# Hybrid attention layer on eight cores: key chunks projected in token order, first loads and reciprocals moved

## What was changed

Key chunks are projected with `xsT` read in the order of tokens (a moving operand whose columns are 128 elements apart in the innermost step), so their whole chain is in that order; cosines and sines are held in both orders, `kp16` and GpSimd's copies are gone, and NCH falls from 5 to 4. The first loads are spread over three queues: x tiles 0 and 1 from SyncE, the identity, the gain and tiles 2 and 3 from ScalarE, the first weights from GpSimd without waiting for x. ScalarE scales the last 8 of the 26 half blocks of weights, VectorE keeps two of the first four transposed tiles. The load of `w_out` is cut into eight and issued with groups 8 to 15. Mixer B's reciprocals and divisions stand one job later.

```diff
+NHV = 2 * WCOLS.index(C_GA)          # 18: half blocks 18 to 25 are scaled by ScalarE
-NXT, NCH, NSO, NSG, NPJ, NWS, NKP = 4, 5, 6, 4, 4, 4, 2
+NXT, NCH, NSO, NSG, NPJ, NWS = 4, 4, 6, 4, 4, 4
-        def project_fm(n, g, col):
+        def project_fm(n, g, col, keys=False):
+            order = (lambda t: t.rearrange("p (r a j) -> p j a r", r=NR, a=NA)) if keys else (lambda t: t)
...
-                i = e.matmul(pj(g)[:], lhsT=w16[:, dc, col:col + 128], rhs=xsT[n % 2][:, dc, :],
+                i = e.matmul(pj(g)[:], lhsT=w16[:, dc, col:col + 128], rhs=order(xsT[n % 2][:, dc, :]),
...
     def scalar(e):   # project
+        def scale_weights(h):
+            c0 = WCOLS[h // 2]
+            e.wait_ge(d_ws[h % NWS], 16 * (h // NWS + 1))
+            for x in range(4):
+                dc = 4 * (h % 2) + x
+                i = e.activation(out=w16[:, dc, c0:c0 + 256], in_=wst[h % NWS][:, x, :], func=AF.Identity,
+                                 scale=gain_sb[:, dc:dc + 1])
+            i.then_inc(s_wa, 1)
+        e.dma_start(out=ident_sb[:], in_=T["ident"]).then_inc(d_const, 16)
+        e.dma_start(out=gain_sb[:], in_=T["gain_pc"]).then_inc(d_const, 16)
+        for k in (2, 3):
+            load_x_tile(e, k)
...
+                if n == 0 and i >= 9:
+                    scale_weights(NHV + i - 9)
+            elif kind == "vb" and n == 0:
+                scale_weights(NHV + 4 + i)
     def gpsimd(e):   # project
-        e.wait_ge(d_xt[1], 64)
         for h in range(10):
+            if h == 2:
+                e.wait_ge(d_xt[1], 64)
             load_weights(h)
...
-            for x in range(k - 4, k + 1) if i == NQK - 1 else (k - 4,):
-                if i >= 4 and not is_q(x):
-                    to_token_order(x)
     def sync(e, load_first_pair):
-        for k in range(4):
+        for k in range(2):
             load_x(k)
...
     def scalar(e):   # attend
-            g = ended(k, 1)
+            g = ended(k, 2)
             if g is not None and GROUPS_OUT[g].kind == "tok" and GROUPS_OUT[g].c >= 4:
                 reciprocal(g)
     def vector(e):   # attend
-            g = ended(k, 2)
+            g = ended(k, 3)
             if g is not None and GROUPS_OUT[g].kind == "tok" and GROUPS_OUT[g].c >= 4:
                 divide(g)
     def gpsimd(e):   # attend
-        P["stored"](e, NTB)
-        e.wait_ge(P["s_pj"], NG * NTB)
-        e.dma_start(out=wo16[:], in_=T["w_out"].rearrange("(c p) e -> p c e", p=128)).then_inc(d_wo, 16)
         for G in GROUPS_OUT:
...
+            if f == 8:
+                P["stored"](e, NTB)
+                e.wait_ge(P["s_pj"], NG * NTB)
+            if 8 <= f < 16:
+                e.dma_start(out=wo16[:, f - 8, :], in_=wo_view[:, f - 8, :]).then_inc(d_wo, 16)
```

More of the change, by code:

```diff
@@ L36 @@
 WCOLS = [512, 0, 1792, 256, 1280, 2048, 1536, 2304, 2560, 768, 1024, 2816, 3072]
-NHW = 2 * len(WCOLS)
+NHV = 2 * WCOLS.index(C_GA)
 def wblock(col):
@@ L70, in build_nc @@
     sinks_rep = dt("sinks_rep", [128, 4], F32, "ExternalInput")
-    cosT = dt("cosT", [128, S], F32, "ExternalInput")
-    sinT = dt("sinT", [128, S], F32, "ExternalInput")
+    cosT = dt("cosT", [2, 128, S], F32, "ExternalInput")
+    sinT = dt("sinT", [2, 128, S], F32, "ExternalInput")
     masks = dt("masks", [NMASK, 128, 2, 512], BF16, "ExternalInput")
@@ L157, in projection_buffers @@
         xsT=[sb(f"xsT{i}", [128, 8, TB], BF16) for i in range(2)],
-        cosb=[sb(f"cosb{i}", [128, TB], F32) for i in range(2)], sinb=[sb(f"sinb{i}", [128, TB], F32) for i in range(2)],
+        cosb=[sb(f"cosb{i}", [128, 2, TB], F32) for i in range(2)], sinb=[sb(f"sinb{i}", [128, 2, TB], F32) for i in range(2)],
         sq16=[sb(f"sq16_{i}", [128, TB], BF16) for i in range(NCH)],
@@ L163, in projection_buffers @@
         o16=[sb(f"o16_{i}", [128, TB], BF16) for i in range(NSO)],
-        kp16=[sb(f"kp16_{i}", [128, TB], BF16) for i in range(NKP)],
         g16=[sb(f"g16_{i}", [128, TB], BF16) for i in range(NSG)],
@@ L175, in project @@
     cosb, sinb, sq16, qc16, rinv, ta, tb, tc = (B[n] for n in ("cosb", "sinb", "sq16", "qc16", "rinv", "ta", "tb", "tc"))
-    o16, kp16, g16, vst, vast = (B[n] for n in ("o16", "kp16", "g16", "vst", "vast"))
+    o16, g16, vst, vast = (B[n] for n in ("o16", "g16", "vst", "vast"))
     tr_ps, pj_ps, ms_ps, rot_ps, va_ps = (B[n] for n in ("tr_ps", "pj_ps", "ms_ps", "rot_ps", "va_ps"))
@@ L181, in project @@
     d_const = sem("d_const")
-    d_o16, d_kp, d_g16, d_vst = sems("d_o16", NSO), sems("d_kp", NKP), sems("d_g16", NSG), sems("d_vst", 2)
+    d_o16, d_g16, d_vst = sems("d_o16", NSO), sems("d_g16", NSG), sems("d_vst", 2)
     d_vast, d_xsT = sem("d_vast"), sems("d_xsT", 2)
-    s_w = sem("s_w")
+    s_w, s_wa = sem("s_w"), sem("s_wa")
     s_ss, s_ln, s_rs, s_xs16 = sem("s_ss"), sem("s_lnss"), sem("s_rstd"), sem("s_xs16")
@@ L189, in project @@
     s_sq, s_qc, s_lnv, s_rinv = sem("s_sq"), sem("s_qc"), sem("s_lnv"), sem("s_rinv")
-    s_ta, s_tb, s_tc, s_o16, s_kp = sem("s_ta"), sem("s_tb"), sem("s_tc"), sem("s_o16"), sem("s_kp")
+    s_ta, s_tb, s_tc, s_o16 = sem("s_ta"), sem("s_tb"), sem("s_tc"), sem("s_o16")
     s_g16, s_vb, s_va = sem("s_g16"), sem("s_vb"), sem("s_va")
@@ L196, in chain @@
         return n * NQK + i
-    is_q = lambda k: QK[k % NQK][2] == "q"
-    qs_of_slot = lambda k: sum(is_q(x) for x in range(k % NSO, k + 1, NSO))
-    ks_upto = lambda k: sum(not is_q(x) for x in range(k + 1))
     def wait_o16_free(e, k):
         if k >= NSO:
[L206 to L209, removed]
+            e.wait_ge(d_o16[k % NSO], 16 * (k // NSO))
     def wait_pj_free(e, g):
@@ L231, in wait_xsT, with load_x_tile, wait_scaled @@
             e.wait_ge(d_xsT[n % 2], 64 * ((n + 1) // 2))
+    def load_x_tile(e, k):
+        xv = T["x"].rearrange("(n j a r) d -> n r a j d", j=NJJ, a=NA, r=NR)
+        for a in range(NA):
+            e.dma_start(out=xt[k % NXT][32 * a:32 * a + 32, :], in_=xv[k // 4][k % 4][a]).then_inc(d_xt[k % NXT], 16)
+    def wait_scaled(e, h):
+        if h < NHV:
+            e.wait_ge(s_w, h + 1)
+        else:
+            e.wait_ge(s_wa, h - NHV + 1)
     def stored(e, n):
         for s in range(NSO):
-            e.wait_ge(d_o16[s], 16 * sum(is_q(k) for k in range(s, n * NQK, NSO)))
-        for s in range(NKP):
-            e.wait_ge(d_kp[s], 16 * len(range(s, ks_upto(n * NQK - 1), NKP)))
+            e.wait_ge(d_o16[s], 16 * len(range(s, n * NQK, NSO)))
         for s in range(NSG):
@@ L249, in project_fm @@
             if n == 0:
-                e.wait_ge(s_w, 2 * wblock(col) + 2)
+                wait_scaled(e, 2 * wblock(col) + 1)
             for dc in range(8):
-                i = e.matmul(pj(g)[:], lhsT=w16[:, dc, col:col + 128], rhs=xsT[n % 2][:, dc, :],
+                i = e.matmul(pj(g)[:], lhsT=w16[:, dc, col:col + 128], rhs=order(xsT[n % 2][:, dc, :]),
                              start=(dc == 0), stop=(dc == 7))
@@ L268, in project_vb @@
             if n == 0:
-                e.wait_ge(s_w, 2 * wblock(C_VB + 256) + 2)
+                wait_scaled(e, 2 * wblock(C_VB + 256) + 1)
             for dc in range(8):
@@ L291, in tensor @@
             if kind == "qk":
-                project_fm(n, g, QK[i][0])
+                project_fm(n, g, QK[i][0], QK[i][2] == "k")
             elif kind == "vb":
@@ L361, in scalar @@
             rms(j, j + 1)
-            if j >= 1:
-                keep_turned(j - 1)
-        keep_turned(3)
+        for j in (2, 3):
+            keep_turned(j)
         for g, (n, kind, i) in enumerate(GROUPS):
@@ L417, in rotate_cos @@
                 e.wait_ge(s_tc, k - NCH + 1)
-            e.scalar_tensor_tensor(out=ta[cs][:], in0=pj(g)[:], scalar=gv[:, gc:gc + 1], in1=cosb[n % 2][:],
+            e.scalar_tensor_tensor(out=ta[cs][:], in0=pj(g)[:], scalar=gv[:, gc:gc + 1], in1=cosb[n % 2][:, int(QK[i][2] == "k"), :],
                                    op0=ALU.mult, op1=ALU.mult).then_inc(s_ta, 1)
@@ L425, in rotate_sin @@
                 e.wait_ge(s_tc, k - NCH + 1)
-            e.tensor_tensor(out=tb[k % NCH][:], in0=rot_ps[:], in1=sinb[n % 2][:], op=ALU.mult).then_inc(s_tb, 1)
+            e.tensor_tensor(out=tb[k % NCH][:], in0=rot_ps[:], in1=sinb[n % 2][:, int(QK[i][2] == "k"), :], op=ALU.mult).then_inc(s_tb, 1)
         def normalise(n, i):
@@ L447, in copy_va, with keep_turned @@
             e.tensor_copy(out=vast[:], in_=va_ps[:]).then_inc(s_va, 1)
-        for j in range(4):
-            scale_x(j)
+        def keep_turned(j):
+            e.wait_ge(s_tr, j + 1)
+            e.tensor_copy(out=xsT[0][:, :, j * 128:(j + 1) * 128], in_=tr_ps[j][:]).then_inc(s_x0, 1)
+        scale_x(0)
+        scale_x(1)
+        keep_turned(0)
+        scale_x(2)
+        keep_turned(1)
+        scale_x(3)
         for h in range(4):
             scale_weights(h)
-        weights_at = {0: (4, 5), 1: (6, 7), 3: (8, 9), 5: (10, 11), 6: (12, 13), 8: (14, 15), 9: (16, 17), 10: (18, 19),
-                      11: (20, 21), 12: (22, 23)}
```

(55 more changed lines are left out.)

## The program it belongs to

```python
hdn  = rmsnorm(x, norm_gain)                       # x: 8 x 4096 x 1024, float32
proj = einsum("bsd,de->bse", hdn, w_in)            # w_in: 1024 x 3328
q_a, k_a, v_a, g_a, q_b, k_b, v_b, g_b = split(proj)
q, k = rope(rmsnorm(q, gain_q), pos), rope(rmsnorm(k, gain_k), pos)   # per head of 64, both mixers
o_a = banded_attention(q_a, k_a, v_a, 127, sinks) * silu(g_a)         # 8 query heads on 2 key heads
o_b = dilated_attention(q_b, k_b, v_b) * silu(g_b)   # (window, dilation) = (128,1), (512,4), (2048,16),
                                                     # merged by their softmax denominators
out = x + concat(o_a, o_b) @ w_out                   # w_out: 1024 x 1024
```

## The kernel as it stood

| | before |
|---|---|
| time, median of 3 runs | 1065.67 us (1063.89 to 1071.2) |
| profiled execution: its time / span of the slowest core | 1070.03 us / 1068.5 us |
| spans of the eight cores | 1045.6 to 1068.5 us |
| busy: PE, PEld, DVE, ACT, POOL | 829.0, 446.6, 696.2, 636.7, 359.3 us |
| 0 to 107 us: PE, DVE busy, granted clock 0.97 and 0.87 | 57.0, 78.9 us |
| 470 to 960 us: PE, ACT busy | 354.4, 340.8 us |
| granted TensorE clock, 600 to 900 us | 0.81 |
| DMA `MTs<-Mx` on the chain that ended last | 5% |

### Its profile

The page is one execution under the profiler, slowest core; times in us unless marked ns, Lnnn a source line. Parts: engine busy times, 40 slices in busy tenths (PEclk is TensorE's granted clock), DMA queues, the critical chain, the costliest instruction groups (busy, mean ns, idle before and its releaser), DMA issues.

```text
span 1068.5 us, 23645 instructions; the slowest of 8 cores (1045.6 to 1068.5 us)
## 1 busy us (share of the span) xinstructions
PE 829.0 (78%) x7456; PEld 446.6 (42%) x7456; DVE 696.2 (65%) x884; ACT 636.7 (60%) x952; POOL 359.3 (34%) x272
## 2 busy tenths in 40 slices
PE   1657789898998989899854567766677777898897
PEld 1213334343433334344433455554455555643343
DVE  1799384867859394958544677776667777853233
ACT  4562567667576677657674776667996767720000
POOL 1455154463726254545514432222441021110000
PEclk9988899999999999999976787778988878889999
DMA  8876855462636364253498863543877539049898
GB/s 201 231 192 175 180 119 148 90 167 66 162 86 143 106 128 124 60 145 77 112 178 196 197 160 93 134 106 82 175 183 186 148 111 213 4 121 306 276 301 256
DMA packets 178696, 163.94 MB, mean 153 GB/s; under 512 B 121232, under 2 KB 151952, under 8 KB 178064
## 3 DMA queue, kind: packets, MB, share of 16 engines
q1 hardware_dynamic: 156896, 117.33, 47.3%
q0 software_dynamic: 6320, 19.93, 6.9%
q10 hardware_dynamic: 15360, 25.18, 6.7%
HBM read 108.90 MB, written 48.23 MB: 147 GB/s over the span
## 4 chain that ended last, share of the span: by engine, by line
PE 36%; ACT 19%; issue 16%; DVE 14%; DMA 10%; SPq 2%; ACTq 2%; POOL 1%; DVEq 1%; POOLq 0%
PE pj_ps L252 16%; ACT Pb L848 9%; PE st_ps L1065 5%; DMA MTs<-Mx 5%; PE ol_ps L1065 5%; PE ol_ps L783 3%; DVE tot L904 3%; DMA wst<-w_in 3%; ACT junk L308 2%; PE st_ps L722 2%; ACT qc L329 2%; DVE tb L426 2%; ACT sq L325 2%; DVE w L395 2%; DMA mt<-MTs 2%
## 5 line engine op out<-in xcount | busy, mean ns | idle before, releaser
L252 PE MATMUL pj_ps<-xsT,w 128*128 128x512 bf16 x1344 | 313.6, 388 | 14.2 <-DVE w L395 5.3
L848 ACT ACTIVATE Pb<-st_ps 128x1024 bf16<-128x1024 f32 (+1 forms) x236 | 227.1, 1011 | 57.1 <-PE st_ps L722 56.1
L783 PE MATMUL ol_ps<-Pb,V 128*64 128x128 bf16 (+1 forms) x1616 | 170.0, 270 | 70.1 <-DVE M L914 47.6
L496 POOL TENSOR_TENSOR tc<-ta,tb 128x512 f32<-128x512 f32 x104 | 134.1, 1290 | 209.9 <-DVE tb L426 209.8
L252 PEld LDWEIGHTS pj_ps<-xsT,w 128*128 128x128 bf16 x1344 | 130.2, 99 | 176.2 <-issue 32.3
L884 DVE TENSOR_TENSOR Pb<-Pb,mask_b 128x1024 bf16<-128x1024 bf16 (+1 forms) x172 | 136.1, 806 | 62.2 <-ACT Pb L848 61.7
L783 PE MATMUL ol_ps<-Pb,ones_sb 128*64 128x128 bf16 (+1 forms) x1616 | 167.4, 266 | 3.5 <-issue 3.5
L722 PE MATMUL st_ps<-Qc,Kc 64*128 64x128 bf16 (+1 forms) x1616 | 115.0, 265 | 59.8 <-ACT Pb L848 58.6
L418 DVE SCALAR_TENSOR_TENSOR ta<-pj_ps,gv,cosb 128x512 f32<-128x512 f32 x104 | 76.9, 740 | 121.8 <-ACT qc L329 121.8
L783 PEld LDWEIGHTS ol_ps<-Pb,V 128*64 128x64 bf16 x1616 | 104.7, 129 | 112.3 <-issue 106.3
L433 DVE TENSOR_TENSOR o<-tc,rinv 128x512 bf16<-128x512 f32 x104 | 147.6, 1431 | 0.0
(11 more groups left out here) (51 smaller groups left out, 905.6 us busy)
## 6 DMA issues: line engine op xcount, KB each, us to landing
xt<-x SPq DMA_DIRECT2D x128, 128.0 KB, 3.7
x<-x SPq DMA_DIRECT2D x128, 128.0 KB, 6.4
out<-acc ACTq DMA_DIRECT2D x128, 128.0 KB, 5.8
wst<-w_in POOLq DMA_DIRECT2D x26, 512.0 KB, 5.9
QTs<-o SPq DMA_DIRECT2D x64, 128.0 KB, 3.7
GTs<-g ACTq DMA_DIRECT2D x64, 128.0 KB, 3.4
Qc<-QTs SPq DMA_DIRECT2D x16, 512.0 KB, 9.1
Gc<-GTs SPq DMA_DIRECT2D x16, 512.0 KB, 6.8
```

Of the source, the lines that this page charges most:

```text
L252: i = e.matmul(pj(g)[:], lhsT=w16[:, dc, col:col + 128], rhs=xsT[n % 2][:, dc, :], start=(dc == 0), stop=(dc == 7))
L496: e.tensor_tensor(out=tc[cs][:], in0=ta[cs][:], in1=tb[cs][:], op=ALU.add).then_inc(s_tc, 1)
L783: i = e.matmul(at(ol[p, t, :]), lhsT=ones_sb[:] if t else v[h], rhs=pb[:, h, col:col + width], start=begin, stop=J.last and col + width == ...
L848: e.activation(out=Pb[k % NP][:, :, J.col0:], in_=st_ps[k % 2][:, :, J.col0:], func=AF.Exp).then_inc(s_exp, 1)
```

## Measured

Slower: a run takes 13.5% more time than it did.

The changed kernel takes 1210.08 us (median of 4 runs, 1207.76 to 1215.75) where the kernel before takes 1065.67 us: the ratio is 1.135, with a 95% interval of 1.1276 to 1.1423. It is slower by 144 us; I had forecast 56 us faster. Slow runs of the kernel before (beside the experiments they show a lower granted clock on the cores of one die or both) are left out of its times here: one of four beside the changed kernel, and five of thirteen beside the experiments, whose other eight have a median of 1060.94 us.

A forecast was written before the change was run, and what follows sets the result against it. It took TensorE's identity wait, then VectorE, to limit the first block, a nearly full TensorE the projection, and waits on divisions and sums the attention. 13 + 8 + 10 + 15 + 10 = 56 us off 1065.67 gave 1010 us, range 985 to 1050.

The forecast's parts named there:

- five gains: Whole kernel: identity 13 us, first block 8, no GpSimd copies 10, `w_out` load 15, later reciprocals 10; sum 56 us.
- the strongest rival: Projection: 320 matmuls reading the strided operand at half the pace add 73 us, about 1083 us; chance one in eight.
- The earlier identity: Start: identity loaded first from another queue, first weights no longer behind x, gives back about 13 of TensorE's 14.8 us wait.
- VectorE's lighter first block: First block: thirty-two weight scalings, 12.2 us of VectorE's time, move to ScalarE; counted as 8 us.
- No copies by GpSimd: Projection, 110 to 430 us: VectorE's `tb` comes sooner without GpSimd's copies; about 10 us over the whole stage.
- The later load of `w_out`: Attention: spreading the load that a gate product's store lies behind shortens the wait on divisions; about 15 us.
- The reciprocals a job later: Attention, mixer B: a job of slack turns about 10 us of ScalarE's 47.5 us wait into time.

The follow-up runs named there:

- ten column orders: The changed kernel with another column order for each key chunk (steps of 2 to 128 elements, runs of 2 to 32 columns), against the changed kernel: 1086.82 us.

## Review

### Why the prediction was wrong

The cause of the loss is the strided moving operand. Each of the 320 key matmuls (5 chunks, 8 matmuls, 8 blocks) reads its 512 columns 256 bytes apart in the innermost step, and then takes 0.86 us where one with its columns side by side takes 0.22. Shown from both sides: with the operand's view alone put into the kernel before, that kernel went from 1060.94 to 1264.14 us, and with it alone taken out of the changed kernel, that went from 1210.08 to 1017.73 us. The projection, whose end TensorE sets, is 724 us long with the stride and 531 or 533 without it.

The step that failed is the bound for this operand. The prediction summed five gains to 56 us and put the stride at nothing; it named it as the strongest rival, at half the pace and 73 us, with one chance in eight. The rival's mechanism was the right one, but its price was wrong: the measured pace is a quarter, not half. Its chance was too small, and the prediction did not even follow it through: one chance in eight for 1083 us does not go with 0.09 for slower by over 1%, and the range up to 1050 us left it out. No row of the kernel before had such an operand: its scores read queries in runs of at least 8 neighbours, which the test of ten column orders shows to be free. What was missing was a price, and a missing price on the busiest engine should have widened the range to both sides. At 0.64 us more for each, 320 matmuls are 206 us. The projection became 193 us longer with the operand alone put in. It is less because 58 us of TensorE's idle time (94 to 36 us) vanish behind the longer chunks. It would be less still, by some 45 us as I estimate from TensorE's busy time (437 to 688 us), if the granted clock did not fall to 0.50 in the course of a key chunk, so that the queries behind it go at 0.43 us a matmul.

The Trainium skill says in "SBUF — State Buffer" (the note on cachelines in the section "Door 1: The DMA port swizzle") that successive accesses to one 16-byte line go at full bandwidth, that at least two per line are needed to absorb the latency, and that each access that crosses to a new line pays a penalty. By that rule the key matmuls had to slow down, by an amount that the page does not give. The ten column orders agree on the 16 bytes, but not on the two: two columns in a line still cost double (3.6 and 3.8 us a chunk for 1.9), and only four or more were free.

The other terms, read without the stride's loss:

- All five together were to bring 56 us. Without the strided operand the changed kernel takes 1017.73 us, 43 us less than the kernel before beside it (1060.94). The sum was nearly right by luck. The reciprocals, forecast at 10 us, brought about 40 of it: with them put back as well, the kernel takes 1057.27 us. The other four, forecast at 46 us, brought together the 4 us that are left, which are not clear of noise.
- The earlier identity (13 us) and VectorE's lighter first block (8 us): nothing, or less. TensorE's first wait only moved from the identity, 14.8 us, to the rotation matrix, 17.9 us, since it waits for all the constants at once. That wait was not what set the start, either: in the kernel before, the last transposes began at 22.1 us, held by scaled tiles of x, and the first projection at 25.5 us, held by scaled weights; with the change they began at 22.0 and 24.4. VectorE's busy time from 55 to 106 us fell from 51.0 to 32.0 us, but ScalarE, which took over the scalings, waited 13.6 us for those weights. The first gate chunk came 4 us later, at 104.9 us for 100.7 on the median of the cores. Which edit of the first block made it later stays open.
- No copies by GpSimd (10 us): about 10 us on the median of the cores, where the stretch from the first block's first gate to the projection's end fell from 429 to 420 us; the later first gate takes 4 of it back. No run has the copies' removal alone, and on the slowest core nothing is left (531 and 533 us). TensorE's wait for `tb` was halved on that core, from 48.1 to 25.1 us, and its wait for ScalarE's squares rose from 9.1 to 33.7 us in its place. VectorE's normalisation went only from 1322 to 1217 ns.
- The later load of `w_out` (15 us): 6 to 9 us, as what is left of the attention's gain (by the median of the cores and by the slowest); it was not run alone. The first store of a gate product landed 8.2 us after its issue, where it had taken 23.5.
- The reciprocals a job later (10 us): 44 us of attention, the term most undersized. Put back where they were, they made the attention 402 us in place of 358. ScalarE waited 45.4 us for sums with its next exponentials behind that wait; a job later it waits 10.8. I had taken the granted clock of 0.81 for a limit on what could be won; it rose with the gain, to 0.89, so that TensorE's own busy time for the same work fell from 282 to 252 us. Whether the shorter waits raised the clock or the other way round is not settled by these runs.

### What to carry to other kernels

Before a moving operand is given a stride, count how many of its columns lie in each 16 bytes: here four columns of bf16 were free, two cost double, one fourfold. So a reordering that TensorE is to do for nothing must keep four successive columns in each 16 bytes; only orders whose runs lie within such a stretch were measured. A new access pattern on the engine that sets the end, for which no row of the trace has a price, is not a tail risk but the first term to bound, and one chunk with the new view would have shown it. An in-order engine that waits for a sum holds up everything behind it, and moving that wait one job back was worth 44 us of attention here.

### What the runs showed of the hardware

A matmul whose moving columns lie 16 bytes or more apart took four times as long as one with four or more in each 16 bytes (7.0 to 7.5 us a chunk of eight for 1.9), and one with two in each 16 bytes twice as long (3.6 to 3.8). A third step in the pattern cost nothing (1.9 us with 32 columns side by side).

The duration of a strided matmul did not follow TensorE's clock: weight loads stood 0.86 us apart while the granted clock went from 1.00 to 0.50 within one chunk. The slow matmuls drew the clock down though TensorE's records show it busy all the time: 1.00 at the start of a key chunk, 0.50 in the 4 us after it, where unstrided matmuls stood 0.43 us apart. With the strided operand alone put into the kernel before, the projection's mean clock fell from 0.97 to 0.84. The orders with two columns in 16 bytes, at half the pace, left it at 1.00.
